# A three-part decoder layer on eight cores: the order of its feed-forward tiles, the path of the attention outputs, and the loading of the modulation weights

## The chip, the cores and the metric

One Trainium2 chip with eight cores. Each core works on two of the sixteen sequences, and the cores exchange nothing. The metric is the device time of the slowest core, in microseconds (us); the time of a kernel is the median of several runs.

## The reference

One layer of a decoder with three residual parts: a gated feed-forward (F1), a token mixer, and a second gated feed-forward (F2). Each part normalises its input, shifts and scales it, and multiplies its output by a gate; the nine vectors (three shifts, three scales, three gates) come from `silu(c) @ w_ada`, a matrix of 1024 x 9216.

```python
mod = (c_act @ w_ada[l] + b_ada[l]).reshape(B, N_MOD, D)[:, :, None, :]
sh1, sc1, g1, sh2, sc2, g2, sh3, sc3, g3 = [mod[:, j] for j in range(N_MOD)]
u = modulate(rmsnorm(h, ffn1_norm[l]), sh1, sc1)
h = h + 0.5 * g1 * swiglu(u, ffn1_w_gate[l], ffn1_w_up[l], ffn1_w_down[l])
u = modulate(rmsnorm(h, mix_norm[l]), sh2, sc2)
h = h + g2 * hybrid_mixer(u, ...)
u = modulate(rmsnorm(h, ffn2_norm[l]), sh3, sc3)
h = h + 0.5 * g3 * swiglu(u, ffn2_w_gate[l], ffn2_w_up[l], ffn2_w_down[l])
```

The mixer projects `u`, runs four heads of differential attention and four heads of latent attention (both causal), normalises the outputs (per head in the first group, over all 512 columns in the second), multiplies them by gains (`diff_subln`, `mla_out_norm`), puts them side by side (1024 columns) and multiplies by `w_out`. D is 1024, the inner width of a feed-forward 2816, a sequence 2048 tokens.

## The kernel before

**Tiles.** A core's 4096 tokens are cut into eight tiles (t = 0 to 7) of 512 tokens, four for each sequence. The residual `h` of a tile is [128 features, 8 groups, 512 tokens] in f32; two tiles are in SBUF at a time (`h0`, `h1`), the others wait in DRAM (`s_h`). A feed-forward of a tile is `gate_up` (L718), 11 steps `fp` of two 128-wide columns of gate and up, each 4 x 8 matmuls of 128 x 512, and `down` (L756), 176 matmuls. Tiles 0 and 1 do F1 together (the joint stage, `gate_up(0, hook_j, joint=True)` and `down_first`), so that each weight loaded serves both; the matmuls of tile 1 read `mix` there, those of tile 0 `uF`.

**Weights.** `Ring.load` (L544) hands out six buffers `wf` in turn, 512 KB each in bf16. The first use of a weight loads f32 from DRAM by a casting DMA issued on GpSimd (POOL) and SyncE (SP) writes the bf16 copy back (`s_gu`, `s_dn`, `s_out`); each later use is one DMA issued on SP. A load waits until PE has done with the buffer's old content. The modulation weights (`w_ada`, 36 pieces of 512 KB in bf16, four for each of the nine vectors) pass through the same ring once. `ada(m, bank)` (L603) loads the four pieces of vector m one behind the other and does 16 matmuls with two columns for each (`psall<-cab,wf`); `derive(m)` makes the vector from them. It is called from hooks at the end of a step `fp`: in the joint stage for m = 4, 3 and 2 at fp 2, 5 and 8, later for m = 5, 6, 7 and 8 by the table `extra` (L1093). `convert` (L772) loads the gate and up weights of F2 ahead, by the table `ahead`.

**Mixer.** `attention(t)` (L911) leaves the outputs of the first four heads in f32 in `uM` (`onat`) and those of the others in bf16 in `lat` (`onatm`). At its end VectorE (DVE) multiplies each of the eight heads by its reciprocal norm into a buffer `bt`, PE turns it by four transposes (`psall<-cm,bt`, 128 x 128, 32 for a tile), and ScalarE (ACT) copies it with the gain into `oT`, [128, 8 heads, 512 tokens]. `out_proj(t)` (L1004) multiplies `w_out` with `oT` and adds to `h`. There is one `oT`, so tile t's output projection stands ahead of the end of mixer t + 1.

**Order.** The program is written as segments that carry a virtual time, one unit for each feed-forward. `Graph.schedule` (L153) lays out the whole program by estimated costs: on each engine, of what is ready it takes what has the earliest virtual time. This fixes one order for each engine, and the engines run it in order, waiting on semaphores. The mixers are spread over the units by the table `mixers`. The units 2 to 15 are F1 of tiles 2, 3, 4, then F2.0, F1.5, F2.1, F1.6, F2.2, F1.7, and F2 of tiles 3 to 7 (L1086).

In the trace most instructions have the line L313, that of a helper; so the rows are read by tile names: `uF`, `actv`, `mix` and `wf` are those of a feed-forward, `uM` and `wm` of the mixer's projections, `pt`, `qm` and `mix` of attention, `cab` and `modT` of modulation, `oT` of the output projection.

## Time and profile before

| | us |
|---|---|
| median of the three runs | 2885.83 |
| the three runs | 2877.9, 2885.83, 3078.88 |
| span of the profiled execution, slowest core (core 5) | 2873.0 |
| span of its fastest core (core 6) | 2844.9 |
| PE busy in it | 2703.4 (94%) |
| DVE, ACT, POOL busy | 1548.8, 1195.1, 601.3 |

The span runs from the first to the last instruction of a core; of the profiled execution this alone is known. It lies 4.9 us below the lowest run and 12.8 us below the median. A matmul is pipelined, and its busy time overlaps that of the next; so the time from one to the next is what it costs, and idle time of PE is what is left of a stretch.

### The profile page before, as it was taken

What the parts mean: (1) busy time and instruction counts of PE and PEld (TensorE: products, weight loads), DVE (VectorE), ACT (ScalarE), POOL (GpSimd) and SP (SyncE); (2) the same over time, 40 slices, a digit from 0 to 9 for tenths busy, and PEclk for the clock granted to TensorE, in tenths of its full rate; (3) what the DMA queues carried; (4) which work ended last, traced back from release to release, by engine and by line L of the source; (5) the groups of instructions that cost most, each with busy time, mean ns of one, the idle gap of its engine ahead of it and who ended that gap; (6) DMA issues with size and microseconds to landing.
All of it is one profiled execution on the core that took longest, in us unless ns stands there. A gap on an engine that the chain in (4) does not pass through costs nothing.

```text
span 2873.0 us, 39752 instructions; the slowest of 8 cores (2844.9 to 2873.0 us)
## 1 busy us (share of the span) xinstructions
PE 2703.4 (94%) x15649; PEld 1346.0 (47%) x15649; DVE 1548.8 (54%) x3005; ACT 1195.1 (42%) x1970; POOL 601.3 (21%) x565
## 2 busy tenths in 40 slices
PE   3989889799989989999999999999999999999998
PEld 1444344444544445544554544545444554455443
DVE  2432665956556535466434456877558457543543
ACT  3210423533634245442544651534463574466411
POOL 1111221412034220250203311060230221220110
PEclk8999999999999999999999999999999999999999
DMA  9788977887986795464444546557355445344353
GB/s 206 143 148 205 250 176 223 215 260 220 247 212 217 176 220 198 140 229 147 153 165 138 196 141 208 170 166 235 115 185 185 134 138 209 106 136 168 118 188 112
DMA packets 150763, 517.09 MB, mean 180 GB/s; under 512 B 15536, under 2 KB 32304, under 8 KB 141104
## 3 DMA queue, kind: packets, MB, share of 16 engines
q1 hardware_dynamic: 133296, 453.39, 48.0%
q0 software_dynamic: 17280, 61.15, 13.7%
q8 instruction: 124, 2.03, 0.3%
q14 instruction: 63, 0.52, 0.1%
HBM read 479.89 MB, written 95.73 MB: 200 GB/s over the span
## 4 chain that ended last, share of the span: by engine, by line
PE 77%; DVE 11%; DMA 8%; ACT 2%; issue 1%; POOL 1%; SPq 0%; DVEq 0%; POOLq 0%
PE psall L313 77%; DVE mt L313 2%; DVE bt L313 1%; DVE nt L313 1%; DVE h L313 1%; DMA mix<-w_ada 1%; DMA wf<-w_dn 1%; DMA mt<-pos 1%; DMA wf<-w_gu 1%; DMA s_dn<-wf 1%; DVE pt L313 1%; DVE junk L313 1%; DMA h<-xT 1%; DMA wf<-s_gu 1%; DVE mix L313 1%
## 5 line engine op out<-in xcount | busy, mean ns | idle before, releaser
L313 PE MATMUL psall<-uF,wf 128*128 128x512 bf16 x5280 | 1429.8, 384 | 36.7 <-DMA wf<-w_gu 13.7
L313 PEld LDWEIGHTS psall<-uF,wf 128*128 128x128 bf16 x5280 | 507.4, 99 | 563.3 <-issue 48.1
L313 ACT ACTIVATE pt<-psall 128x512 bf16<-128x512 f32 (+3 forms) x896 | 488.2, 559 | 510.5 <-PE psall L313 507.5
L313 PE MATMUL psall<-actv,wf 128*128 128x512 bf16 x2640 | 693.2, 380 | 5.8 <-DMA wf<-w_dn 5.5
L313 DVE SCALAR_TENSOR_TENSOR ft<-ft,psall 128x512 f32<-128x512 f32 x352 | 240.1, 684 | 417.9 <-ACT ft L313 417.2
L313 ACT ACTIVATE ft<-psall 128x512 f32<-128x512 f32 x352 | 209.5, 596 | 591.2 <-PE psall L313 588.2
L313 PEld LDWEIGHTS psall<-actv,wf 128*128 128x128 bf16 x2640 | 251.4, 98 | 258.9 <-DMA wf<-w_dn 7.8
L313 PE MATMUL psall<-mix,pt 128*128 128x129 bf16 x3264 | 340.0, 221 | 25.9 <-DVE pt L313 18.9
L313 PEld LDWEIGHTS psall<-mix,pt 128*128 128x128 bf16 x3264 | 251.6, 98 | 222.4 <-DVE pt L313 35.3
L313 DVE SCALAR_TENSOR_TENSOR h<-psall,SC,h 128x512 f32<-128x512 f32 x192 | 143.3, 748 | 371.9 <-PE psall L313 371.6
L313 DVE TENSOR_TENSOR actv<-ft,psall 128x512 bf16<-128x512 f32 x330 | 225.8, 684 | 182.2 <-PE psall L313 179.9
L313 PE MATMUL psall<-uM,wm 128*128 128x512 bf16 x896 | 295.6, 386 | 7.7 <-ACT uM L313 4.7
L313 POOL TENSOR_TENSOR sq<-h 128x512 f32<-128x512 f32 x175 | 193.5, 1112 | 419.6 <-DVE h L313 403.3
L313 POOL TENSOR_TENSOR ac<-h 128x512 f32<-128x512 f32 x25 | 29.1, 1164 | 926.3 <-DVE h L313 785.2
L313 PE MATMUL psall<-mix 128*128 128x512 bf16 (+1 forms) x576 | 209.7, 370 | 1.3 <-ACT mix L313 1.2
L313 POOL TENSOR_TENSOR ac<-ac,sq 128x512 f32<-128x512 f32 x150 | 202.2, 1348 | 9.1
L313 DVE TENSOR_TENSOR nt<-h,rs 128x512 f32<-128x512 f32 x192 | 148.2, 793 | 30.5 <-ACT rs L313 20.7
L313 PEld LDWEIGHTS psall<-uM,wm 128*128 128x128 bf16 x896 | 88.2, 99 | 118.6 <-issue 8.9
L313 ACT ACT_TABLE_LOAD x108 | 138.6, 1283 | 2.8 <-PEq L361 1.1
L313 PE MATMUL psall<-oT,wf 128*128 128x512 bf16 x512 | 125.4, 383 | 4.7 <-DMA wf<-w_out 3.3
L313 PE MATMUL psall<-wm,uM 128*128 128x256 bf16 x512 | 124.4, 273 | 0.0
L313 PE MATMUL psall<-mix,wf 128*128 128x512 bf16 x528 | 121.7, 383 | 0.0
(98 smaller groups left out, 2044.5 us busy)
## 6 DMA issues: line engine op xcount, KB each, us to landing
wf<-s_gu SPq DMA_DIRECT2D x307, 512.0 KB, 4.9
wf<-s_dn SPq DMA_DIRECT2D x104, 512.0 KB, 3.8
wm<-s_in SPq DMA_DIRECT2D x63, 512.0 KB, 4.9
wf<-w_gu POOLq DMA_DIRECT2D x44, 512.0 KB, 10.4
s_gu<-wf SPq DMA_DIRECT2D x44, 512.0 KB, 9.0
wf<-s_dn SPq DMA_DIRECT2D x52, 384.0 KB, 4.1
s_h<-h SPq DMA_DIRECT2D x16, 1024.0 KB, 7.7
h<-s_h SPq DMA_DIRECT2D x16, 1024.0 KB, 7.6
```

The costliest lines, as they stand in the source:

```text
L313: ins = getattr(eng, o.fn)(**o.kw)
```

## The change

There are three parts.

1. All of F1 is put ahead of F2: the units 2 to 7 are F1 of tiles 2 to 7, the units 8 to 15 F2 of tiles 0 to 7. The mixers get new places: the last ends at 14.1 and not at 14.6.
2. The normalised attention outputs are stored to DRAM in bf16 (`s_o`), 512 KB for each group of heads, by SP. `out_proj` loads them with two DMAs that turn them (`dma_start_transpose`, also on SP). The transposes on PE and the copies on ACT are gone. The gain moves into the output weights: `scale_out` multiplies a piece of `w_out` on DVE, eight operations of 128 x 256, once after its first load. The second group's normalisation is done in place, one operation for each 128 tokens.
3. The modulation weights are loaded one piece at a time: in the joint stage two pieces at fp 0 and one at each later fp, later one piece at fp 0, 3, 6 and 9 of F1.3 to F1.6. `convert` runs at fp 1, 4, 7 and 10 of F1.3 to F1.7.

```diff
+    s_o = scratch("s_o", [NT, 512, 1024], BF16)
-        oTR = [Res(f"oT{h}") for h in range(8)]
+        oTR = [Res(f"oT{h}") for h in range(2)]
-        btmp = Rot([tile(f"bt{i}", [128, 512], BF16) for i in range(4)])
+        onb, onbR = tile("onb", [128, 4, 4, 128], BF16)
...
                     G.dma("pool", f"{self.name}c{i}", 128 * cols * 4, w=[res], after=after, out=buf[:, 0:cols], in_=src[:, 0:cols])
+                    if fix:
+                        fix(buf, res)
...
+        def scale_out(buf, res):
+            for k in range(8):
+                g = gsm[:, 0:1] if k < 4 else gsm[:, 2 + k:3 + k]
+                TS(wv(buf)[:, k, :], wv(buf)[:, k, :], g, None, ALU.mult, r=[res, gsmR], w=[res])
...
-        def ada(m, bank, bufs=None):
+        def ada(m, bank, bufs=None, pieces=range(4)):
-            for j in range(4 * m, 4 * m + 4):
+            for j in [4 * m + i for i in pieces]:
...
-            for h in range(8):
-                ob, obR = btmp.next()
-                o3 = ob[:].rearrange("p (q d) -> p q d", q=4)
-                if h < 4:
-                    TT(o3, onat[:, h, :, :], orr[:, h * 4:h * 4 + 4].unsqueeze(2).broadcast_to([128, 4, 128]), ALU.mult, [uMR[2 * h], uMR[2 * h + 1], orrR], [obR])
-                    g = gsm[:, 0:1]
-                else:
-                    TT(o3, onatm[:, :, h - 4, :], orr[:, 16:20].unsqueeze(2).broadcast_to([128, 4, 128]), ALU.mult, latR[0:4] + [orrR], [obR])
-                    g = gsm[:, 6 + h - 4:7 + h - 4]
-                bk = mb.next()
-                psb = PS[bk].bitcast(BF16)
-                for q in range(4):
-                    G.op("pe", "transpose", 57.0, r=[obR, cmR], w=[PR[bk]], out=psb[:, q * 128:(q + 1) * 128], in_=ob[:, q * 128:(q + 1) * 128], identity=ident)
-                ACTI(oT[:, h, :], psb[:, 0:512], AF.Identity, [PR[bk], gsmR], [oTR[h]], ps=True, scale=g)
+            so = s_o[t].rearrange("(q p) n -> p q n", p=128)
+            for h in range(4):
+                TT(onb[:, :, h, :], onat[:, h, :, :], orr[:, h * 4:h * 4 + 4].unsqueeze(2).broadcast_to([128, 4, 128]), ALU.mult, [uMR[2 * h], uMR[2 * h + 1], orrR], [onbR])
+            G.dma("sp", "os0", 524288, r=[onbR], w=[s_oR[t][0]], out=so[:, :, 0:512], in_=onb[:].rearrange("p q h d -> p q (h d)"))
+            for q in range(4):
+                v = onatm[:, q, :, :].rearrange("p h d -> p (h d)")
+                TS(v, v, orr[:, 16 + q:17 + q], None, ALU.mult, r=latR[0:4] + [orrR], w=latR[0:4])
+            G.dma("sp", "os1", 524288, r=latR[0:4], w=[s_oR[t][1]], out=so[:, :, 512:1024], in_=onatm.rearrange("p q h d -> p q (h d)"))

         def out_proj(t, s):
             b = t // 4
+            for i in range(2):
+                G.dma("sp", f"ol{i}", 524288, r=[s_oR[t][i]], w=[oTR[i]], fn="dma_start_transpose", out=oT[:, 4 * i:4 * i + 4, :], in_=s_o[t][:, 512 * i:512 * i + 512])
             for j in range(4):
-                buf, res = wf.load(w_out[j], s_out[j], ("out", j))
+                buf, res = wf.load(w_out[j], s_out[j], ("out", j), fix=scale_out)
...
+        mods = [(m, i) for m in (2, 4, 3, 5, 7, 6, 8) for i in range(4)]
+        def next_mod(bank):
+            m, i = mods.pop(0)
+            ada(m, bank, pieces=(i,))
+            if i == 3:
+                derive(m)
         def hook_j(fp):
-            m = {2: 4, 5: 3, 8: 2}.get(fp)
-            if m:
-                ada(m, jb)
-                derive(m)
+            for _ in range(2 if fp == 0 else 1):
+                next_mod(jb)
...
-        order = [(1, 2), (1, 3), (1, 4)]
-        for t in range(3):
-            order += [(2, t), (1, t + 5)]
-        order += [(2, t) for t in range(3, 8)]
+        order = [(1, t) for t in range(2, 8)] + [(2, t) for t in range(8)]
-        mixers = [(0, 2.0, 3.1), (1, 3.1, 4.7), (2, 4.7, 6.9), (3, 6.9, 9.5), (4, 9.5, 10.75), (5, 10.75, 12.0), (6, 12.0, 13.15), (7, 13.15, 14.6)]
+        mixers = [(0, 2.0, 3.1), (1, 3.1, 4.4), (2, 4.4, 6.1), (3, 6.1, 8.1), (4, 8.1, 9.1), (5, 9.1, 10.4), (6, 10.4, 12.1), (7, 12.1, 14.1)]
...
+                if 3 <= x <= 6 and fp % 3 == 0:
+                    next_mod(fb)
+                elif 3 <= x <= 7 and fp % 3 == 1:
+                    convert([rest.pop(0)])
```

What this moves in the engines' orders is shown at three places. The first is PE in the joint stage, around the second of the three modulation vectors before. `cab,wf` are the modulation matmuls, `uF,wf` and `mix,wf` those of gate and up for tiles 0 and 1. Before:

```order
L313 MATMUL psall<-uF,wf 128x512 x16
L313 MATMUL psall<-mix,wf 128x512 x16
L313 MATMUL psall<-cab,wf 128x2 x64
L313 MATMUL psall<-uF,wf 128x512 x8
L313 MATMUL psall<-mix,wf 128x512 x8
L313 MATMUL psall<-uF,wf 128x512 x9
```

In the changed program, in the same stage:

```order
L313 MATMUL psall<-cab,wf 128x2 x16
L313 MATMUL psall<-uF,wf 128x512 x16
L313 MATMUL psall<-mix,wf 128x512 x16
L313 MATMUL psall<-uF,wf 128x512 x16
L313 MATMUL psall<-mix,wf 128x512 x16
L313 MATMUL psall<-cab,wf 128x2 x16
```

The 64 modulation matmuls in a row, four buffers of the ring, have become 16 for each step `fp`, one buffer.

The second place is PE at the end of mixer 0, within gate and up of F1.3. `mix,pt` are the last matmuls of attention, `cm,bt` the transposes, `uM,wm` the first projections of mixer 1. Before:

```order
L313 MATMUL psall<-mix,pt 128x129
L313 MATMUL psall<-uF,wf 128x512 x35
L313 MATMUL psall<-cab,wf 128x2 x48
L313 MATMUL psall<-cm,bt 128x128 x16
L313 MATMUL psall<-cab,wf 128x2 x15
L313 MATMUL psall<-cm,bt 128x128 x4
L313 MATMUL psall<-cab,wf 128x2
L313 MATMUL psall<-cm,bt 128x128 x12
L313 MATMUL psall<-uF,wf 128x512 x44
L313 MATMUL psall<-uM,wm 128x512 x35
```

Now:

```order
L313 MATMUL psall<-uF,wf 128x512
L313 MATMUL psall<-mix,pt 128x129
L313 MATMUL psall<-uF,wf 128x512 x62
L313 MATMUL psall<-cab,wf 128x2 x16
L313 MATMUL psall<-uF,wf 128x512 x39
L313 MATMUL psall<-uM,wm 128x512 x46
```

The transposes are gone from PE, and one piece of modulation stands where a whole vector stood; between attention and the next mixer there are only long runs of gate and up.

The third place is the queue of SP at the end of mixer 0. `s_u` holds the mixer inputs in DRAM, `s_gu` the gate and up weights, `onb` and `lat` the attention outputs. Before:

```order
L313 DMA h<-xT 128x2048 x2
L313 DMA s_u<-actv 128x4096
L313 DMA wf<-s_gu 128x2048 x3
L313 DMA uM<-s_u 128x4096
L313 DMA wf<-s_gu 128x2048
L313 DMA s_gu<-wf 128x2048
```

Now:

```order
L313 DMA s_u<-actv 128x4096
L313 DMA wf<-s_gu 128x2048 x2
L313 DMA s_o<-onb 128x4x512
L313 DMA uM<-s_u 128x4096
L313 DMA wf<-s_gu 128x2048 x2
L313 DMA s_o<-lat 128x4x512
L313 DMA s_gu<-wf 128x2048
L313 DMA_TRANSPOSE oT<-s_o 128x4x512
L313 DMA wf<-s_gu 128x2048
L313 DMA wm<-s_in 128x2048
L313 DMA_TRANSPOSE oT<-s_o 128x4x512
L313 DMA wf<-s_gu 128x2048
```

Two stores and two turning loads for each tile now stand between weight loads; each turning load waits at the head of the queue for the landing of its store.

## Rows read from the trace of the kernel before

**Rows 1.** Cores of the profiled execution: span and mean granted clock.

```profile
core 5: 2873.0 us, clock 0.980
core 6: 2844.9 us, clock 0.988
```

**Rows 2.** Busy us, share of the span and instructions of each engine, from the page.

```profile
PE 2703.4 (94%) x15649; PEld 1346.0 (47%) x15649; DVE 1548.8 (54%) x3005; ACT 1195.1 (42%) x1970; POOL 601.3 (21%) x565
```

**Rows 3.** What PE waited for: us in total, times, longest.

```profile
PE psall L313 <- DVE pt L313: 18.9, 22, 4.4
PE psall L313 <- DMA wf<-w_gu: 13.7, 3, 5.0
PE psall L313 <- DVE bt L313: 12.3, 13, 3.3
PE psall L313 <- DMA wf<-w_ada: 7.9, 3, 4.4
PE psall L313 <- DMA wf<-w_out: 3.3, 2, 2.8
```

**Rows 4.** PE in time, the joint stage's first modulation vector: start, us.

```profile
101.98 1.74 PE L313 MATMUL psall<-cab,wf 128*128 128x2 bf16 x64
```

**Rows 5.** Stretches: us, PE, PEld, DVE, ACT, POOL busy, PE clock, DMA share, GB/s.

```profile
102.00:114.00 12.00, 8.03 (x87) 4.17 (x86) 2.83 (x10) 1.19 (x2) 2.64 (x5) 0.86 0.95 139
150.00:164.00 14.00, 9.26 (x90) 4.58 (x88) 3.06 (x10) 1.20 (x2) 2.92 (x6) 0.76 0.87 114
200.00:216.00 16.00, 10.99 (x96) 5.29 (x95) 3.65 (x10) 1.39 (x3) 3.17 (x6) 0.79 0.92 130
108.00:150.00 42.00, 42.00 (x189) 18.76 (x188) 15.24 (x23) 7.16 (x12) 2.37 (x5) 0.96 0.90 181
216.00:288.00 72.00, 72.00 (x335) 32.58 (x334) 17.82 (x25) 4.84 (x8) 8.80 (x11) 1.00 0.83 206
396.00:404.00 8.00, 4.39 (x31) 1.98 (x30) 5.16 (x11) 0.00 (x0) 0.93 (x1) 0.82 1.03 218
556.00:580.00 24.00, 11.94 (x117) 7.14 (x115) 19.48 (x18) 8.26 (x13) 19.82 (x17) 0.64 1.02 303
744.00:756.00 12.00, 9.03 (x113) 5.18 (x112) 5.58 (x24) 4.35 (x9) 0.53 (x1) 1.00 1.03 323
1296.00:1872.00 576.00, 570.87 (x3326) 289.55 (x3325) 319.75 (x642) 257.35 (x429) 102.14 (x88) 1.00 0.50 164
1920.00:2520.00 600.00, 586.07 (x3531) 302.64 (x3529) 378.52 (x752) 293.42 (x494) 120.76 (x101) 1.00 0.50 163
```

**Rows 6.** PE in time at the end of mixer 0.

```profile
562.60 0.59 PE L313 MATMUL psall<-cab,wf 128*128 128x2 bf16 x16 [4.37 <-DMA wf<-w_ada]
...
572.45 0.58 PE L313 MATMUL psall<-cm,bt 128*128 128x128 bf16 x4 [3.27 <-DVE bt L313]
```

**Rows 7.** PE in time at the end of mixer 1.

```profile
846.72 0.22 PE L313 MATMUL psall<-cm,bt 128*128 128x128 bf16 x1
846.77 0.38 PE L313 MATMUL psall<-oT,wf 128*128 128x512 bf16 x1
```

**Rows 8.** DVE in time at the end of mixer 0.

```profile
557.46 6.69 DVE L313 TENSOR_TENSOR bt<-uM,orr 128x512 bf16<-128x512 f32 x4
564.07 9.90 DVE L313 TENSOR_TENSOR bt<-lat,orr 128x512 bf16<-128x512 bf16 x4
```

**Rows 9.** Groups of instructions: count, busy us, mean ns, idle before.

```profile
L313 PE MATMUL psall<-cm,bt 128*128 128x128 bf16 x256 | 28.7, 230 | 13.4 <-DVE bt L313 12.3 <-DVE modT L313 1.1
L313 DVE TENSOR_SCALAR mt<-mt 128x512 f32<-128x512 f32 x24 | 12.4, 537 | 0.1
```

**Rows 10.** DMA issues: count, KB each, median us to landing.

```profile
wf<-s_gu SPq DMA_DIRECT2D x307, 512.0 KB, 4.9
wf<-w_gu POOLq DMA_DIRECT2D x44, 512.0 KB, 10.4
actv<-w_ada POOLq DMA_DIRECT2D x4, 512.0 KB, 17.9
```

More of the change, by code:

```diff
@@ L110, in _link, with dma @@
             s.append(o)
-    def dma(self, eng, stream, nbytes, r=(), w=(), after=None, **kw):
-        o = Op(len(self.ops), eng, "dma_start", kw, 950.0 if eng == "pool" else 60.0)
+    def dma(self, eng, stream, nbytes, r=(), w=(), after=None, fn="dma_start", **kw):
+        o = Op(len(self.ops), eng, fn, kw, 950.0 if eng == "pool" else 60.0)
         o.dma = True
@@ L542, in __init__, with load @@
                 self.i = 0
-            def load(self, src, scr, key, cols=2048, reuse=True, after=None):
+            def load(self, src, scr, key, cols=2048, reuse=True, after=None, fix=None):
                 i = self.i % len(self.bufs)
@@ L792, in build @@
         s_uR = [Res(f"su{t}") for t in range(NT)]
+        s_oR = [[Res(f"so{t}_{i}") for i in range(2)] for t in range(NT)]
         def spill(t, s):
@@ L1011, in out_proj @@
                     for h in range(8):
-                        MM(bk, PS[bk], wv(buf)[:, h, c * 128:(c + 1) * 128], oT[:, h, :], h == 0, h == 7, [res, oTR[h]])
+                        MM(bk, PS[bk], wv(buf)[:, h, c * 128:(c + 1) * 128], oT[:, h, :], h == 0, h == 7, [res, oTR[h // 4]])
                     evac(STT(H[s][:, m, :], PS[bk], SC[:, 1, 2, b, m:m + 1], H[s][:, m, :], ALU.mult, ALU.add, [PR[bk], scR[1][2], HR[s][m]], [HR[s][m]]))
@@ L1083, in n1 @@
                 apply_norm(s, 0, t // 4, st, uF, uFR, ntmp)
-        order = [(1, 2), (1, 3), (1, 4)]
-        for t in range(3):
-            order += [(2, t), (1, t + 5)]
-        order += [(2, t) for t in range(3, 8)]
+        order = [(1, t) for t in range(2, 8)] + [(2, t) for t in range(8)]
         order = [(f, t, n % 2) for n, (f, t) in enumerate(order)]
-        mixers = [(0, 2.0, 3.1), (1, 3.1, 4.7), (2, 4.7, 6.9), (3, 6.9, 9.5), (4, 9.5, 10.75), (5, 10.75, 12.0), (6, 12.0, 13.15), (7, 13.15, 14.6)]
+        mixers = [(0, 2.0, 3.1), (1, 3.1, 4.4), (2, 4.4, 6.1), (3, 6.1, 8.1), (4, 8.1, 9.1), (5, 9.1, 10.4), (6, 10.4, 12.1), (7, 12.1, 14.1)]
         rest = [("gu", a, b) for a in range(11) for b in range(2)]
-        extra = {(2, 2): 5, (3, 2): 6, (4, 2): 7, (5, 7): 8}
-        ahead = {2: (5, 7, 9), 3: (0, 1, 3, 4, 5, 6, 7, 8, 9, 10), 4: (0, 4, 5, 6, 7, 8, 9, 10)}
         def hook_f(x):
             def hook(fp):
-                if fp in ahead.get(x, ()):
+                if 3 <= x <= 6 and fp % 3 == 0:
+                    next_mod(fb)
+                elif 3 <= x <= 7 and fp % 3 == 1:
                     convert([rest.pop(0)])
-                m = extra.get((x, fp))
-                if m:
-                    ada(m, fb)
-                    derive(m)
             return hook
```

## The prediction

> **What bounds the kernel now.** I first read the cores: the slowest took 2873.0 us at a mean granted clock of 0.980, the fastest 2844.9 us at 0.988, with the same program [rows 1]. So part of the time is a lower clock of TensorE, and where the clock falls belongs to the question. Then the page: PE is busy 2703.4 of 2873.0 us, the others 54% at most [rows 2]. A gain must come from work taken off PE, from its idle time, or from the stretches at the lower clock. What PE waited for is a list of small items [rows 3]: 18.9 us for masked attention weights (`pt`), 13.7 for gate and up weights at their first load, 12.3 for the attention outputs to be turned (`bt`), 7.9 for modulation weights. Last I asked for stretches. In the second half PE is idle 5.1 us in 576 and 13.9 in 600; so most of its 169.6 us of idle time lies before that, and a good part of it beside modulation weights [rows 5].
>
> As a scale: with nothing in its way PE does 335 wide matmuls in 72 us, 0.215 us each; 64 modulation matmuls take 1.74 us [rows 4, 5]. One weight buffer serves 16 wide matmuls, 3.44 us; the five others of the ring are 17.2 us of PE's work ahead.
>
> **The change part by part, modulation in the joint stage.** Before, four pieces in a row take four of the six buffers. When PE reaches them, the next gate and up weights have no buffer until the step before is done; their load takes 10.4 us to land [rows 10], the modulation matmuls cover 1.74 us of it [rows 4], and PE stands for the rest; the three waits for `w_gu` sum to 13.7 [rows 3]. The granted clock then falls: 0.86, 0.76 and 0.79 in the three stretches, part of each at 1.2 GHz. What each lost by count: 87 matmuls less 64 are 23 wide ones, 4.9 + 1.7 = 6.7 of 12 us, lost 5.3; 90 give 26, 7.3 of 14, lost 6.7; 96 give 32, 8.6 of 16, lost 7.4 [rows 5]. Sum 19.4 us. With one piece for each step the ring holds two whole steps, and a load has a step's 64 matmuls, 13.8 us, to land in. I take the whole as saved, and give 2 us back for the DMA queues: their share was 0.90 while PE ran free [rows 5]. Bounds of this part: 0 to 19.4.
>
> **Modulation later.** Vector m = 5 in F1.2 leaves PE idle 8.00 - 4.39 = 3.6 us around 400; the fourth piece of m = 7 and the weights behind it 3.0 us around 750 [rows 5]. At the end of mixer 0 two troubles meet: pieces of m = 6 that land late (4.37 us for one) and transposes that wait for DVE (3.27 for one) [rows 6], and the clock is 0.64. By count: 117 matmuls, 64 of modulation, 32 transposes, 21 wide: 4.5 + 1.7 + 1.8 = 8.0 of 24 us, lost 16.0 [rows 5]. Sum 22.6 us. The 16 pieces still come, singly, in F1.3 to F1.6. They keep between nothing and all of this; I put 3 us, as each has a whole third of gate and up to be loaded in.
>
> **Attention outputs.** The 256 transposes leave PE. Each is started 0.05 to 0.06 us ahead of the next matmul [rows 7], so 256 x 0.055 = 14.1 us; the busy time of the group, 28.7, is the upper bound [rows 9]. The waits for `bt` go: 12.3 less the 3.3 already counted at mixer 0, 9.0 us [rows 3, 6]. What is late next there is nothing of PE's: behind the last attention matmuls stand long runs of gate and up, and the output projection comes later. The copies on ACT I count as nothing: it is busy 42% of the span [rows 2], and no wait for `oT` stands among PE's longer ones.
>
> On DVE four of the eight multiplications remain as they are and four become narrower in form. At mixer 0 the eight took 6.69 + 9.90 us [rows 8] while GpSimd was busy 19.82 of 24 us [rows 5]; the new ones stand in the same place, and the evacuations of gate and up queue behind them. I charge 3 us, between 0 and the 16.6 that they took.
>
> The gains move into `w_out`: four pieces x eight operations of 128 x 256. The trace has no such form; between nothing (hidden) and 32 x 0.54 = 17.2 us, by the operation of 128 x 512 in f32 [rows 9]. PE waited 3.3 us for `w_out` at first load [rows 3]; that stays, and I add 3 us for the first piece's eight operations.
>
> Sixteen stores and sixteen turning DMAs of 512 KB join SP's queue. The stores look like the other 512 KB stores. The trace shows no turning DMA. Nearest is the plain load of 512 KB, 4.9 us to landing; a far one is a load of 512 KB in the crowd at the start of the kernel, 17.9 [rows 10]. Except for the last tiles each is issued about a unit ahead of its use. What counts is how long SP is held: behind it wait the weight loads, and PE has 17.2 us in hand. Each turning DMA also waits for its store to land. By the nearest row, twice 4.9 us fits into 17.2; I charge 2 us, bounds 0 to the price of the third rival.
>
> The Trainium skill speaks against this step. Its page "VectorE: DVE Perf Modes", section "The three transpose paths", gives 1309 ns for a 128 x 128 block by DMA and advises TensorE where PSUM will do. Worked out from that page as an estimate, 16 blocks one after another are 20.9 us for each DMA, and the sum would be some 200 us more, a little beyond the third rival. Its page "Advanced Engine Details and Errata", section "X-Bar Transpose (TRN2)", says that on this chip such DMAs are as fast as plain ones; by it the sum stays as it is. No run here shows either yet.
>
> **Order of the units.** It moves work and adds none: the same 14 units, spills and loads. The cold loads of F2's down weights move from unit 5 to unit 8 with attention beside them in both. I put it at 0; between the idle shares of the two late stretches, 0.9% and 2.3% [rows 5], it could give or take 1.4% of some 1500 us, 21 us at most.
>
> **The sum.** 19.4 + 22.6 + 14.1 + 9.0 = 65.1 us off; 2 + 3 + 3 + 3 + 2 = 13 us on: 52 us less. From the span of the profiled execution 2873.0 - 52 = 2821. That span lies 4.9 us under the lowest run and 12.8 us under the median; with the middle of these, 9 us, a timed run should show 2830 us. Against 2885.83 this is 1.9% less. About 2% is what a measurement of this kernel can tell from no change.
>
> **Rivals.** First, *new waits take the old places* (a smaller gain). For it: in the joint stage the DMA engines were already at 0.90 while PE ran; the same loads in a stage that is 19 us shorter need more than that. Against it: before, ten loads came in three steps, now nine, and 0.90 was held with PE running free. Then the joint part gives half and the single pieces keep half: 52 - 9.7 - 8.3 = 34 us, 2848 us.
>
> Second, *the spread of attention gives more*. For it: the late stretch, where mixers 5 to 7 were packed into 1.15 to 1.45 units each, idles 2.3% against 0.9% [rows 5], and the 18.9 us of waits for `pt` belong to attention; the last two mixers now get 1.7 and 2.0 units. Against it: most of those waits are single matmuls at the diagonal and don't care for density. At the bound, 52 + 21 = 73 us: 2809 us.
>
> Third, *SP is held by the turning DMAs* (slower). If SP can issue nothing while one runs, a tile's pair holds it twice its length, and the ring runs dry after 17.2 us. The gain of 52 us is eaten when each of eight pairs overruns by 6.5 us, so from 11.9 us for each. At 17.9 us, the far row [rows 10], the overrun is 35.8 - 17.2 = 18.6 us, eight times 149 us: 2830 + 149 = 2979 us. For it: the queue is in order and there is no row for the operation. Against it: an ordinary DMA of that size lands in 4.9 us.
>
> **How the numbers follow.** The forecast has 0.55, the first rival 0.22, the second 0.14, the third 0.09. The forecast's own range is 2812 to 2848 by the bounds of its charges, and about 0.55 of it lies below 2828, the 2% mark. So faster by over 2%: 0.30 + 0.14 = 0.44; slower: 0.09; within: 0.47. The range 2795 to 2868 reaches past the second rival and the first; outside it are the third rival and the tails, 0.2.
>
> **What would show it.** In the changed profile: no wait for `w_gu` of 4 to 5 us in the joint stage, and a granted clock of 1.00 between 70 and 280 us; no row for `bt`, and `w_ada` waits under 3 us; the stretch at the end of mixer 0 at a clock near 1; output projections that do not wait for `oT`. A turning DMA should land within some 10 us. Wrong would be long waits for `s_gu` just behind turning DMAs (third rival), or as much idle time for `w_ada`, `w_gu` or DVE as before (first).

## The result, and the profile of the changed kernel

| | before | after |
|---|---|---|
| median of eight runs each, us | 2878.94 | 2865.29 |
| lowest, us | 2873.02 | 2855.62 |
| span of the profiled execution, slowest core, us | 2873.0 | 2854.1 |

The ratio of the times is 0.9954, 95% interval 0.9934 to 0.9974: some 13 us less, where 52 were forecast. (Every ratio here leaves out executions in which a die ran at a clearly lower clock, and every mean span below, a mean over cores and executions, takes only dies with a mean clock of 0.979 or more.) The profiled execution was the fastest of the eight, 2855.62 us. The median lies 11.2 us above its span, so the 9 us that the forecast put on for that were about right, and the miss is in the kernel.

The cores and the busy times, to be read against [rows 1, 2]:

```profile
core 5: 2841.1 us, clock 0.981
core 7: 2854.1 us, clock 0.983
```
```profile
PE 2683.4 (94%) x15393; PEld 1329.9 (47%) x15393; DVE 1554.8 (54%) x3037; ACT 1173.1 (41%) x1924; POOL 600.7 (21%) x565
```

PE has 256 instructions and 20 us of busy time less. It still waits, under other names [rows 3]. What PE waited for, core 7 (us in total, times, longest):

```profile
PE psall L313 <- DVE ft L313: 20.0, 13, 7.1
PE psall L313 <- DVE pt L313: 17.1, 19, 4.1
PE psall L313 <- DMA wf<-s_gu: 11.1, 5, 4.0
PE psall L313 <- DMA wf<-w_dn: 11.1, 4, 6.3
PE psall L313 <- ACT uF L313: 10.0, 4, 7.2
...
PE psall L313 <- DMA wf<-w_gu: 3.6, 1, 3.6
```

`bt` and `w_ada` (into the ring) are gone and `w_gu` fell from 13.7 to 3.6, as forecast; `w_out` is gone too, which the forecast had left standing. `ft`, `s_gu`, `w_dn` and `uF` have grown by 5 to 6 us each (core 5 before: 14.4, 6.2, 5.5 and 4.7).

Three stretches (us, PE, PEld, DVE, ACT, POOL busy, PE clock, DMA share, GB/s): the joint stage, its end, and what stands behind it. Before (core 5), then after (core 7):

```profile
76.00:216.00 140.00, 126.28 (x724) 58.46 (x722) 50.21 (x88) 22.04 (x37) 15.86 (x30) 0.94 0.81 150
...
288.00:432.00 144.00, 119.87 (x573) 52.55 (x572) 90.31 (x146) 48.40 (x74) 37.52 (x42) 0.92 0.83 211
```
```profile
76.00:216.00 140.00, 140.00 (x778) 65.36 (x777) 56.67 (x94) 24.52 (x42) 15.29 (x29) 1.00 0.94 172
216.00:288.00 72.00, 70.16 (x340) 31.90 (x339) 20.38 (x29) 6.43 (x11) 10.39 (x14) 1.00 0.86 196
288.00:432.00 144.00, 118.34 (x494) 50.77 (x492) 92.36 (x127) 46.99 (x72) 32.63 (x31) 0.88 0.69 193
```

In the joint stage the three lumps (a vector's four pieces in a row) are gone: PE never idles and the clock is 1.00. From 288 to 432 us PE does 494 matmuls where it did 573, but 64 of those were the narrow ones of a modulation vector that now comes later; it does as many matmuls of 512 columns as before (458 and 459) in the same time, at a clock of 0.88 against 0.92. So the stage was won, and behind it PE got no more done than before.

The operations that the old trace did not have, as groups (count, busy us, mean ns, idle before) and as DMA issues (median us to landing), against [rows 9, 10]:

```profile
L313 DVE TENSOR_SCALAR wf<-wf,con 128x256 bf16<-128x256 bf16 x32 | 9.0, 281 | 3.2 <-DMA wf<-w_out 2.6
```
```profile
wf<-s_gu SPq DMA_DIRECT2D x306, 512.0 KB, 4.9
wf<-w_gu POOLq DMA_DIRECT2D x44, 512.0 KB, 8.7
s_o<-onb SPq DMA_DIRECT2D x8, 512.0 KB, 5.5
oT<-s_o SPq DMA_TRANSPOSE x16, 6.6
```

A turning DMA lands after 6.6 us in the median, 1.7 more than a plain load.

**A ledger of lost time.** Waits alone don't show where time goes, since a low clock and slow restarts cost too. So for every matmul I take the time to the start of the next, less its columns at 2.4 GHz (at least 64 columns for the narrow ones: 64 of them took 1.74 us [rows 4], 27 ns each). What is left is lost time of PE. Summed by stretches of the trace and averaged over the eight cores (standard error 0.4 to 2.5 us for a stretch below 1728, some 4 for the last):

```
us from:     first   76   216   432   576   864  1152  1584  1728
        to:     76  216   432   576   864  1152  1584  1728   end   sum
before        28.7 17.9  37.0  30.5  28.2  17.3  21.4   5.0  58.5 244.5
after         32.9  2.1  43.5  23.4  24.7  26.2  24.1  21.8  45.3 244.0
```

Only differences between kernels are read from this. The level holds some 16 us that aren't lost: two cores' traces lack 301 or 302 records of matmuls, in either kernel. And it is one execution of each: in the eight of the changed kernel the mean over the cores went from 2846.3 to 2856.7 us, so sums of two single traces tell kernels apart to some 5 us.

The lost time is the same to half a microsecond (229.2 and 227.8 us on the six cores with complete records). What is shorter is the counted work: 256 x 128 columns are 13.7 us, and the last matmul starts 13.8 us earlier (2849.1 and 2835.3 us, mean of the cores). All that the change won on waits, it gave back. The mean spans agree: 2851.6 us, 14 less than the 2866 of the kernel before. Won: 15.8 us in the joint stage, 7.1 and 3.5 in the two stretches around the ends of mixers 0 and 1, 13.2 in the last. Lost: 4.2 in the opening, 6.5 behind the joint stage, and from 864 to 1728, where the units are others than before, 8.9 (now F1.5 and the beginning of F1.6), 2.7 and 16.8 (now the first use of F2's down weights, in F2.0 from 1569 us; before it stood at 1014, in the 17.3).

### The profile page after: what moved, and what is told of

Read it like the earlier page. It is cut to its first block, busy times and chain, and to the rows that moved or that the text cites. A ratio compares the mean times of both kernels' runs of the same rounds, so it can differ in the third digit from the quotient of the medians.

```text
span 2854.1 us, 39266 instructions; the slowest of 8 cores (2841.1 to 2854.1 us)
## 1 busy us (share of the span) xinstructions
PE 2683.4 (94%) x15393; PEld 1329.9 (47%) x15393; DVE 1554.8 (54%) x3037; ACT 1173.1 (41%) x1924; POOL 600.7 (21%) x565
## 4 chain that ended last, share of the span: by engine, by line
PE 75%; DVE 11%; DMA 7%; ACT 2%; POOL 1%; issue 1%; SPq 1%; DVEq 0%; POOLq 0%
PE psall L313 75%; DVE mt L313 3%; DMA h<-xT 2%; DVE nt L313 2%; SPq L313 1%; DVE h L313 1%; DMA mix<-w_ada 1%; DMA wf<-s_gu 1%; DMA wf<-w_dn 1%; DMA uM<-s_u 1%; DVE lat L313 1%; DMA mt<-pos 1%; DVE pt L313 1%; DVE mix L313 1%; DVE onb L313 1%
## 5 line engine op out<-in xcount | busy, mean ns | idle before, releaser
L313 PE MATMUL psall<-uF,wf 128*128 128x512 bf16 x5280 | 1364.9, 383 | 45.5 <-DVE ft L313 18.7
L313 PE MATMUL psall<-actv,wf 128*128 128x512 bf16 x2640 | 703.4, 381 | 11.1 <-DMA wf<-w_dn 11.1
L313 PE MATMUL psall<-mix,pt 128*128 128x129 bf16 x3264 | 335.5, 221 | 25.5 <-DVE pt L313 16.3
L313 PE MATMUL psall<-uM,wm 128*128 128x512 bf16 x896 | 271.2, 391 | 12.2 <-DMA uM<-s_u 4.7
L313 PE MATMUL psall<-mix 128*128 128x512 bf16 x576 | 209.6, 368 | 5.2 <-ACT mix L313 3.4
L313 POOL TENSOR_TENSOR ac<-h 128x512 f32<-128x512 f32 x25 | 28.8, 1152 | 579.6 <-DVE h L313 541.5
L313 ACT ACTIVATE mix<-psall 128x256 bf16<-128x256 f32 (+2 forms) x128 | 62.7, 490 | 180.3 <-PE psall L313 179.5
L313 PE MATMUL psall<-wm,uM 128*128 128x256 bf16 x512 | 131.2, 277 | 1.3 <-DVE mt L313 1.3
```

Of the source, the lines that this page charges most:

```text
L313: ins = getattr(eng, o.fn)(**o.kw)
```

## Experiments

Each ratio is to the kernel before, run beside it on the same chip, with its 95% interval. The kernels went to the chip in five groups (j1, c1, b1, a1; bc1, ab1, plain, pet; sqd, dnc, dbl, opn; late, jl, sq0, sqj; lm, lmo), not all on one chip; between groups a ratio carries more than its interval. So small differences are read by stretch from the ledgers, one execution each, and in all from the mean spans, in which the kernel before differs by only 1.7 us between the groups (standard errors 0.4 to 1.4 us; of the kernel before beside the changed kernel no cores' spans are known; b1 has no die within the bound):

```
before, by group  2865.1  2866.8  2866.2  2865.3  2865.6
changed kernel    2851.6
j1  2859.7   c1    2857.8   a1   2878.6   bc1  2869.4   ab1 2851.0
dbl 2857.8   plain 2846.1   late 2844.5   pet  2860.1
sqd 2838.7   sq0   2840.4   opn  2848.2   jl   2843.3   dnc 2851.9
sqj 2828.9   lm    2833.3   lmo  2826.6
```

### The parts alone

j1: before, with single pieces in the joint stage only.

```diff
-            m = {2: 4, 5: 3, 8: 2}.get(fp)
-            if m:
-                ada(m, jb)
-                derive(m)
+            for _ in range(2 if fp == 0 else 1):
+                next_mod(jb)
```

> The kernel before, with the modulation pieces one at a time in the joint stage alone (vectors 5 to 8 still come as lumps of four). Prediction's step: 17 us less (19.4 less 2 for the DMA queues). Theory 'the order of the units eats the gain': the same, about -17. Theory 'the single pieces only move the wait' (the stage behind the joint one gives it back): 0 to -5, with the lost time in 290 to 376 us larger than the 33 us of before.

c1: j1, and vectors 5, 7, 6 and 8 singly at fp 0, 3, 6, 9 of F1.2, F1.3, F1.4, F2.0.

```diff
-                m = extra.get((x, fp))
-                if m:
-                    ada(m, fb)
-                    derive(m)
+                if 2 <= x <= 5 and fp % 3 == 0:
+                    next_mod(fb)
```

> The kernel before, with all modulation pieces one at a time (four each in F1.2, F1.3, F1.4, F2.0), order and output path unchanged. Prediction's steps: 17.4 + 19.6 = 37 us less. Theory 'the order of the units eats the gain': the same 37. Theory 'the single pieces only move the wait': the later part gives nothing, so no faster than the kernel with the joint stage alone changed, 0 to -17.

b1: before, with part 2 of the change (outputs through DRAM, turning DMAs, gains in `w_out`). bc1: c1 and b1 together.

```diff
-                bk = mb.next()
...
-                ACTI(oT[:, h, :], psb[:, 0:512], AF.Identity, [PR[bk], gsmR], [oTR[h]], ps=True, scale=g)
+            G.dma("sp", "os0", 524288, r=[onbR], w=[s_oR[t][0]], out=so[:, :, 0:512], in_=onb[:].rearrange("p q h d -> p q (h d)"))
```

> The kernel before, with the attention outputs stored to DRAM and loaded by turning DMAs, gains in w_out; order and lumps unchanged. Prediction's step: 14.1 + 9.0 off, 8 on: 15 us less. Theory 'SP is held by the turning DMAs' (82.6 us of SP in all in the changed kernel's trace): this part alone is slower, up to +24 us, if it alone eats 39 us. Theory 'the order of the units eats the gain': -15.

> The kernel before, with single modulation pieces and with the outputs through DRAM, in the order of before. If the parts add up as measured alone (single pieces about -20, outputs about +20): as fast as before. If the turning DMAs cost by SP's queue wherever they stand: some 20 us slower than the single pieces alone. If the outputs through DRAM were free but for the last tile (12 us wait for oT, because mixer 7 ends at 14.6): -5 to -12.

a1: before, with the new `order` and `mixers`. ab1: the changed kernel with lumps as before, in the joint stage and later.

```diff
-        order = [(1, 2), (1, 3), (1, 4)]
-        for t in range(3):
-            order += [(2, t), (1, t + 5)]
-        order += [(2, t) for t in range(3, 8)]
+        order = [(1, t) for t in range(2, 8)] + [(2, t) for t in range(8)]
```

> The kernel before, with the new order of units and the new places of the mixers; lumps, conversions (units 2 to 4) and the transposes on TensorE unchanged. Prediction's step: 0 (bounds -21 to +21). Theory 'the order of the units eats the gain': up to +39 us (the forecast's 52 less the 13 measured). Theories 'SP is held' and 'the single pieces only move the wait': 0.

> The changed kernel with the modulation weights in lumps of four, as before. Theory 'the single pieces give the gain that there is': as slow as before or slower (-13 + 20 = +7 us against before). Theory 'the single pieces only move the wait': as the changed kernel, -13.

Measured: j1 0.9957 (0.9920 to 0.9995); c1 0.9914 (0.9873 to 0.9955); a1 1.0045 (1.0006 to 1.0084); bc1 0.9977 (0.9944 to 1.0009); ab1 0.9935 (0.9903 to 0.9967). b1 has no interval; with a bound of 0.96 for the clock its cores took 2894.2 us in the mean and those of the kernel before 2872.1, 22 us less. The ledgers (of b1 cores 0 to 3; the 22 us of a1 and ab1 in the joint stage are above 17.9 by two cores each that lost 33):

```
us from:     first   76   216   432   576   864  1152  1584  1728
        to:     76  216   432   576   864  1152  1584  1728   end   sum
j1            33.1  2.1  43.0  31.2  31.7  19.7  21.4   4.8  59.4 246.5
c1            33.0  2.1  42.5  23.0  33.5  21.8  21.4   5.0  60.1 242.6
b1            28.4 18.3  39.2  29.1  39.5  17.7  23.4   5.6  82.4 283.6
bc1           32.7  2.1  39.9  29.0  33.0  14.2  24.7   4.7  84.4 264.8
a1            28.8 22.2  41.7  27.5  27.8  10.6  30.5   7.7  76.3 273.2
ab1           28.1 21.8  39.5  23.9  25.5  19.2  22.5  22.9  46.9 250.5
```

What follows. The joint stage wins 15.8 us in j1 as in the changed kernel; 4.4 come back before 76 us and 6.0 behind it, and by mean span j1 is 5.4 us faster than before. The later single pieces are read from c1 against j1: they win 8.2 us between 432 and 576 and lose 1.8 and 2.1 in the stretches behind; by mean span 1.9 us are left. The theory "the single pieces only move the wait" holds for most of either gain.

ab1 shows where the forecast missed. Parts 1 and 2 with lumps are 15.8 us faster than before by mean span; the forecast's terms for them come to 15.1 (14.1 + 9.0 off, 8 on). Part 3, forecast at 37, adds nothing to that: 2851.0 and 2851.6.

The parts don't add. Outputs through DRAM in the old order cost some 20 us (some 10 beside single pieces: bc1 and c1, each against its group's kernel before), the new order with transposes on PE costs 13 (0.45%), and each is cured by the other. In b1 mixer 7 ends at 14.6, just ahead of the last output projection, and there is nothing left to cover store and turning. PE in time, b1, core 0:

```profile
2684.62 2.97 PE L313 MATMUL psall<-uF,wf 128*128 128x512 bf16 x13
2699.91 12.36 PE L313 MATMUL psall<-oT,wf 128*128 128x512 bf16 x48 [12.32 <-DMA oT<-s_o]
```

In the last stretch b1 loses 24 us more than the kernel before. This wait is 12.3 of them; `uM` and `wm`, other loads that SP issues, are 9.5 where they were 0.4 (core 0). With the new places of the mixers (the last ends at 14.1) the changed kernel has no wait for `oT`. In a1 there is one `oT`, and tile 0's output projection now stands in unit 7; tile 1's transposes must wait for it. PE in time, a1, core 5:

```profile
1215.69 1.89 PE L313 MATMUL psall<-oT,wf 128*128 128x512 bf16 x8
1218.71 3.62 PE L313 MATMUL psall<-oT,wf 128*128 128x512 bf16 x16
1223.03 8.58 PE L313 MATMUL psall<-oT,wf 128*128 128x512 bf16 x39
1231.45 0.39 PE L313 MATMUL psall<-cm,bt 128*128 128x128 bf16 x4
```

Before, tile 1's transposes ended at 858 us; here they begin at 1231, and the mixers behind it are pressed together (a1's last stretch loses 76.3, the changed kernel's 45.3). So it is the copy in DRAM that spares the new order this wait; neither part can be priced alone.

### The turning DMAs

plain: plain loads of the same size, the turning left out. dbl: each turning DMA twice. late: each pair waits for the first matmul of the unit in which its output projection stands. pet: PE turns, ScalarE copies, the store holds turned outputs and the load is plain.

```diff
-w=[oTR[i]], fn="dma_start_transpose", out=oT[:, 4 * i:4 * i + 4, :], in_=s_o[t][:, 512 * i:512 * i + 512])
+w=[oTR[i]], out=oT[:, 4 * i:4 * i + 4, :], in_=s_o[t][:, 512 * i:512 * i + 512].rearrange("(q p) n -> p q n", p=128))
```

> The changed kernel with plain loads of the same 512 KB in place of the sixteen turning DMAs; the turning is left out, so the output projection multiplies outputs that are not turned. Theory 'SP is held by the turning DMAs': clearly faster than the changed kernel, 10 to 30 us (-23 to -43 against before), and the 12 us more that PE loses at the cold down weights (1580 to 1660 us) go back to some 12 of 21. Theory 'the order of the units eats the gain': within 5 us of the changed kernel.

```diff
-            for i in range(2):
+            for i in (0, 0, 1, 1):
                 G.dma("sp", f"ol{i}", 524288, r=[s_oR[t][i]], w=[oTR[i]], fn="dma_start_transpose", ...)
```

> The changed kernel with each turning DMA issued twice, one behind the other. Theory 'SP is held by the turning DMAs' (82.6 us of SP's time in the trace): 5 to 20 us slower than the changed kernel. Theory 'what they hold is covered by the ring' (with plain loads the cores' mean span was 3 us shorter): 0 to 4 us slower.

```diff
                 gate_up(f - 1, hook_f(n + 2))
+                mark = [o for o in G.ops[k0:] if o.fn == "matmul"][0]
...
-w=[oTR[i]], fn="dma_start_transpose",
+w=[oTR[i]], after=mark, fn="dma_start_transpose",
```

> The changed kernel, with each pair of turning DMAs held back until PE has begun the unit in which its output projection stands, so that no pair stands among the loads of F2.0's cold down weights. Theory 'the turning DMAs cost there and nowhere else' (doubling them added 11 us between 1584 and 1728 us and next to nothing elsewhere): the loss of 21.8 us in that stretch falls by 3 to 9 us, and the time by as much. Theory 'the cold down weights are paced by the DMA engines, whatever SP does': 0 to 2 us.

```diff
+                            G.op("pe", "transpose", 57.0, r=srcR + [cmR], w=[PR[bk]], out=psb[:, o:o + 128], in_=src[:, q, h, :], identity=ident)
+                    ACTI(flat[:, g * 1024:(g + 1) * 1024], PS[bk].bitcast(BF16)[:, 0:1024], AF.Identity, [PR[bk]], srcR, ps=True)
```

> The changed kernel with the turning on TensorE (256 transposes, 64 copies on ScalarE), stored already turned to DRAM and loaded by plain DMAs. By the price of the transposes (256 x 0.055 = 14 us) and the waits for VectorE (9 us): 14 to 23 us slower than the changed kernel, so -0 to +10 against before. Theory 'SP is held by the turning DMAs': what is lost on TensorE is won on SP, within 5 us of the changed kernel.

Measured: plain 0.9893 (0.9849 to 0.9937); dbl 1.0009 (0.9988 to 1.0030); late 0.9912 (0.9877 to 0.9948); pet 0.9922 (0.9895 to 0.9949). By mean span plain is 5.5 us and late 7.1 us below the changed kernel, dbl 6.2 and pet 8.5 above it. Lost time between 1584 and 1728 us, where F2.0 loads its down weights for the first time: 21.8 in the changed kernel, 19.0 in plain, 33.0 in dbl, 16.8 in late, 21.6 in pet; elsewhere dbl loses 5.0 more in all, late 2.7. SP's queue at that place in the changed kernel, core 7:

```profile
1574.29 22.91 SPq L313 DMA_TRANSPOSE oT<-s_o  x2
1597.29 1.91 SPq L313 DMA_DIRECT2D s_dn<-wf  x3
```

One pair holds SP 22.9 us; in plain the sixteen loads hold it 0.4 us each in the median, 6.9 us at most in all on any core. Behind it stand the stores of the converted weights; the ring's buffers come free only with them, and so the cold loads (the first ones, f32 through GpSimd) start late. PE in time in the same stretch:

```profile
1593.90 7.90 PE L313 MATMUL psall<-actv,wf 128*128 128x512 bf16 x28 [2.73 <-DMA wf<-w_dn]
1613.81 1.89 PE L313 MATMUL psall<-actv,wf 128*128 128x512 bf16 x4 [6.28 <-DMA wf<-w_dn]
```

Averaged over the cores, PE waits 8.7 us for `w_dn` there; with plain loads 2.4, with the pairs moved 1.0. (Waits by name aren't the price: pet waits 0.2 us for it and loses as much in the stretch.) The mechanism of the third rival is real, mainly at one place of eight, for some 3 to 5 us by the ledger and 5.5 to 7.1 by mean span. The other pairs stand among bf16 loads, where the ring covers them nearly (doubled, they cost 5.0 us in all). The sixteen hold SP 82.6 us in all in this trace (1.7 to 14.7 each, median 3.9; a plain load's issue holds it 0.3).

The Trainium skill's page "VectorE: DVE Perf Modes", section "The three transpose paths", gives 1309 ns for a block of 128 x 128 by DMA; here 6.6 us for 16 blocks are 0.41 us for each, store not counted, so its price for a single block doesn't carry over to a 512 KB transfer. Its page "Advanced Engine Details and Errata", section "X-Bar Transpose (TRN2)", calls such DMAs as fast as regular ones: nearer, with 6.6 against 4.9 us to landing.

pet has 13.4 us of counted work and 5.7 of lost time more than the changed kernel in the traces. The ratios hide it, as the kernel before took 2893.3 us in the mean beside pet and 2878.0 beside the changed kernel; by mean span pet is 8.5 us slower. That is what turning by DMA is worth here against TensorE, less than the 14 to 23 expected.

### The stretch behind the joint stage

sqd: GpSimd's squares for the next tile's norm wait for step fp 4 in F1.2 to F1.6. sq0: in F1.2 alone. opn: the joint stage's second piece stands at fp 9.

```diff
                         sums = squares(hsrcs(nxt[2]), acct, sqt, accr)
+                        held = G.ops[k0]
...
                 gate_up(f - 1, hook_f(n + 2))
+            if sums:
+                G._dep(held, [o for o in G.ops[k0:] if o.fn == "matmul"][128], "raw")
```

> The changed kernel, with the GpSimd squares for the next tile's norm in F1.2 to F1.6 held back until step fp 4 of gate and up. Theory 'GpSimd's squares run beside VectorE's end of the mixers and stretch it': the loss of 41.7 us between 288 and 432 us falls by some 6, that around 549 us (a wait of 7 us for VectorE's ft) goes, VectorE's 128x512 operations of 5 us there become short; 8 to 12 us less than the changed kernel. Theory 'the stage behind the joint one is paced by the DMA engines' (share 1.00 from 300 to 340 us): as the changed kernel, within 4 us.

```diff
-            if sums:
+            if sums and n == 0:
```

> The changed kernel with the GpSimd squares held back in F1.2 alone. Holding them in F1.2 to F1.6 took 12.6 us off between 288 and 432 us and put 5.4 us on between 432 and 576 us. If the 5.4 us come from the squares held back in F1.3 (end of mixer 0): they go, and this is some 5 us faster than holding all. If the loads that were late before are met sooner: they stay.

```diff
-            for _ in range(2 if fp == 0 else 1):
+            for _ in range(2 if fp == 9 else 1):
```

> The changed kernel with the second modulation piece of fp 0 in the joint stage moved to fp 9. Theory 'the piece more in the opening costs the 4.4 us by which single pieces lose there' (28.7 to 33.1 us before 76 us): the loss before 76 us falls by 2 to 4 us, and so does the time. Theory 'the opening is paced by all that is loaded there': no change.

Measured: sqd 0.9927 (0.9911 to 0.9943); sq0 0.9917 (0.9880 to 0.9954); opn 0.9962 (0.9942 to 0.9981).

```
us from:     first   76   216   432   576   864  1152  1584  1728
        to:     76  216   432   576   864  1152  1584  1728   end   sum
sqd           33.0  2.1  30.9  28.8  19.2  27.6  27.8  20.8  46.6 236.8
sq0           32.8  2.1  31.7  25.2  23.1  26.7  27.7  21.5  46.8 237.7
opn           28.9  2.3  45.6  23.8  25.2  27.6  24.1  24.0  46.8 248.2
```

The stretch from 216 to 432 loses 43.5 us in the changed kernel and 30.9 with the squares held, less than before the change (37.0). VectorE in time there, changed kernel, core 7:

```profile
342.29 0.67 DVE L313 TENSOR_TENSOR mt<-tab,psall 128x512 f32<-128x512 bf16 x1
342.89 2.60 DVE L313 TENSOR_TENSOR nt<-h,rs 128x512 f32<-128x512 f32 x2
345.41 5.12 DVE L313 TENSOR_TENSOR mix<-mt 64x512 bf16<-64x512 f32 x1
...
351.08 5.08 DVE L313 TENSOR_TENSOR nt<-h,rs 128x512 f32<-128x512 f32 x2
356.19 0.69 DVE L313 TENSOR_TENSOR mix<-mt 64x512 bf16<-64x512 f32 x1
```

An addition that takes 0.69 us alone (356.19, GpSimd's run over) takes 5.12 while GpSimd squares beside it:

```profile
345.50 1.27 POOL L313 TENSOR_TENSOR ac<-ac,sq 128x512 f32<-128x512 f32 x1
346.72 2.03 POOL L313 TENSOR_TENSOR sq<-h 128x512 f32<-128x512 f32 x2
348.72 1.25 POOL L313 TENSOR_TENSOR ac<-ac,sq 128x512 f32<-128x512 f32 x1
349.92 0.59 POOL L313 DMA_DIRECT2D wm<-w_in  x1
```

It ends at 350.5, when GpSimd has left its run of squares to issue a DMA. The Trainium skill's page "SBUF — State Buffer", section "Who interferes with whom", says that a VectorE instruction with two inputs in SBUF contends with a GpSimd instruction that reads SBUF, and that one of them blocks. The trace agrees: `mix<-mt` and `nt<-h,rs` are stretched, `mt<-tab,psall`, which has one input in PSUM, keeps its 0.67 us.

`nt` is the norm that F1.2 waits for. PE in time, changed kernel, core 7:

```profile
347.65 1.65 PE L313 MATMUL psall<-wm,uM 128*128 128x256 bf16 x9
356.46 1.46 PE L313 MATMUL psall<-uF,wf 128*128 128x512 bf16 x3 [7.17 <-ACT uF L313]
...
368.86 3.36 PE L313 MATMUL psall<-uF,wf 128*128 128x512 bf16 x8 [3.51 <-DVE ft L313]
```

and with the squares held, sqd, core 7:

```profile
347.75 1.28 DVE L313 TENSOR_TENSOR nt<-h,rs 128x512 f32<-128x512 f32 x2
```
```profile
343.14 1.15 PE L313 MATMUL psall<-wm,uM 128*128 128x256 bf16 x9
...
354.25 18.00 PE L313 MATMUL psall<-uF,wf 128*128 128x512 bf16 x69 [3.39 <-DVE ft L313]
```

F1.2's long run of matmuls begins 14.6 us earlier (its first 6 us at a granted clock of 0.50, then 0.98 to 1.00). The theory that the DMA engines alone pace this stretch falls. Half or more is kept: the ledgers' sums are 7.2 (sqd) and 6.3 us (sq0) below the changed kernel's, with 3.7 and 3.6 us come back between 1152 and 1584; the mean spans are 12.9 and 11.2 below. Which of the later squares are held makes no difference: what sqd loses more between 432 and 576 (28.8 against 25.2) it has less in the next stretch (19.2 against 23.1).

In the kernel before, GpSimd's queue is held by a modulation piece that waits for PE, in the midst of the squares, so that part of them runs later. GpSimd in time, before, core 0:

```profile
364.51 0.59 POOL L313 DMA_DIRECT2D wf<-w_ada  x1 [12.29 <-PE psall L313]
```

The changed kernel has no piece in F1.2, and the squares run through at once. But j1 has it and loses 43.0 too; so this is not the whole cause, and why j1 pays there stays open.

opn takes 4.0 us off the opening, as expected of the second piece. The slowest core is not faster than that of the changed kernel: between 216 and 432 and between 1584 and 1728 the trace loses 2 us more each, about what one execution differs from another. By mean span 3.4 us of it are kept.

### Where the pieces stand

jl: the changed kernel, lumps outside the joint stage (fp 2 of F1.2, F1.3, F1.4, fp 7 of F1.5). dnc: the twelve F2 down weights converted ahead, at fp 2, 5, 8 of F1.4 to F1.7.

```diff
-                if 3 <= x <= 6 and fp % 3 == 0:
-                    next_mod(fb)
+                m = {(2, 2): 5, (3, 2): 6, (4, 2): 7, (5, 7): 8}.get((x, fp))
+                if m:
+                    ada(m, fb)
+                    derive(m)
```

> The changed kernel with single modulation pieces in the joint stage only; vectors 5 to 8 come as lumps of four, as before. Theory 'single pieces outside the joint stage only move the wait' (lumps lost 68.7 us between 432 and 1152 us with the lumps, 74.3 with single pieces): as fast as the changed kernel or up to 6 us faster. The prediction's step for the later pieces (19.6 us): 20 us slower than the changed kernel.

```diff
+                elif 4 <= x <= 7 and fp % 3 == 2:
+                    convert([cold.pop(0)])
```

> The changed kernel, with the down weights of F2 converted ahead too (twelve pieces, one each at fp 2, 5 and 8 of F1.4 to F1.7), so that F2.0 loads them in bf16. Theory 'the new order pays at the cold down weights': the loss of 21.8 us between 1584 and 1728 us falls to some 5, and 12 to 16 us are won if the twelve loads cost nothing in F1.4 to F1.7. Theory 'the DMA engines give back what is taken': what goes there comes back between 576 and 1152 us, within 5 us of the changed kernel.

Measured: jl 0.9916 (0.9873 to 0.9960). The prediction's 20 us for the later single pieces are not there; by mean span jl, with lumps, is 8.3 us faster than the changed kernel. From 216 to 1584 us, where the pieces stand in both, jl loses 138.7 and the changed kernel 141.9; where the other 5 us lie isn't shown. The joint stage's single pieces, jl against ab1, win 7.7 us by mean span. dnc 0.9968 (0.9957 to 0.9979): at the down weights 12.3 us lost instead of 21.8, and between 864 and 1152 us, in F1.5 and F1.6, 38.3 instead of 26.2. The 9.5 us won are paid with 12.1 where the loads now stand, and the mean span is that of the changed kernel.

### All together

sqj: sqd, late and jl in one. lm: sqj with vector 5's lump moved out of F1.2 (lumps at fp 2 of F1.3, F1.4 and F1.5 and fp 7 of F1.5). lmo: lm and opn.

```diff
-                m = {(2, 2): 5, (3, 2): 6, (4, 2): 7, (5, 7): 8}.get((x, fp))
+                m = {(3, 2): 5, (4, 2): 6, (5, 2): 7, (5, 7): 8}.get((x, fp))
```

> The changed kernel with three edits together: squares held back in F1.2 to F1.6, turning DMAs held back to their unit, lumps outside the joint stage. If the gains add up (7 + 3 to 9 + 0 to 6 us): 10 to 22 us faster than the changed kernel, some 25 to 35 us faster than before. If each gives its gain back to the next wait, as the change itself did: no more than the 7 us of the squares alone.

> The kernel with the three edits together (squares held back, turning DMAs held back, lumps outside the joint stage), with vector 5's lump moved out of F1.2: lumps in F1.3, F1.4 and two in F1.5. With a lump in F1.2 the stretch from 288 to 432 us lost 37.2 us, without one 29.1. If that is the lump's price: 4 to 8 us faster than the three edits together. If each gain is taken by the next wait: the same, within 3 us, with the loss between 432 and 864 us larger by as much.

> The same, and the second modulation piece of fp 0 in the joint stage at fp 9. Alone on the changed kernel this took 4 us off the opening and gave no time. If the opening's gain is kept once the stage behind it is less crowded: 4 us faster than without it. If it is given back: the same.

Measured: sqj 0.9852 (0.9773 to 0.9931); lm 0.9889 (0.9869 to 0.9909); lmo 0.9864 (0.9847 to 0.9880), 39 us less than before and clear of the changed kernel's interval.

```
us from:     first   76   216   432   576   864  1152  1584  1728
        to:     76  216   432   576   864  1152  1584  1728   end   sum
sqj           32.5  2.1  39.6  24.0  25.5  16.3  24.1  15.1  47.2 226.6
lm            33.4  2.1  32.0  28.6  26.1  25.5  22.6  17.1  47.7 235.0
lmo           28.9  2.1  31.3  25.7  26.0  24.5  24.1  14.9  46.7 224.1
```

The lump in F1.2 costs 7.6 us there (39.6 and 32.0); moved to F1.5 it costs 9.2 between 864 and 1152 (16.3 and 25.5). In these two places its price is about the same, and moving it gained nothing: by mean span lm is 4.4 us slower than sqj, where one expectation had it 4 to 8 us faster. What lmo waits for, core 5, shows it by name; the changed kernel has no row for it:

```profile
PE psall L313 <- DMA wf<-w_ada: 19.5, 5, 5.8
```

Most of the gains add up: by mean span sqd, late and jl win 28.3 us one by one and 22.7 in sqj, and the piece moved out of the opening another 6.7 (lmo against lm). The loads moved in dnc and lm win nothing.

## Why the prediction was wrong, step by step

- **Joint stage, "I take the whole as saved".** The waits and the clock were read rightly: 17.9 us of lost time became 2.1, the clock 1.00. The step that failed is to stop at the stage's end: the DMA pace, charged with 2 us there, cost nothing in it, but 4.2 us came back in the opening (a second piece at fp 0) and 6.5 behind it. Of 17.4 net, 5 remained (7.7 in the new order, jl against ab1).
- **Modulation later, 22.6 off and 3 on.** This step failed whole, and is the largest part of the miss: the single pieces won 1.9 us in the old order (c1 against j1) and cost 8.3 in the new one (jl against the changed kernel). The 16 us at the end of mixer 0 were only partly the pieces': between 432 and 576 us 7.1 were won, and VectorE's end of the mixer still stood beside GpSimd's squares (charged with 3). VectorE, then PE, changed kernel, core 7; one of the first group's four multiplications takes 5.45 us, another 1.28, and PE waits 7.05 for the evacuation behind it:

```profile
546.38 5.45 DVE L313 TENSOR_TENSOR onb<-uM,orr 128x512 bf16<-128x512 f32 x1
```
```profile
556.55 9.76 PE L313 MATMUL psall<-uF,wf 128*128 128x512 bf16 x36 [7.05 <-DVE ft L313]
```

- **Outputs, transposes 14.1.** Right: 13.7 us of counted work went, as much as the change won in all; pet, which puts them back, is 8.5 us slower.
- **Outputs, waits for `bt` 9.0.** They went; PE's waits for `ft`, which stands behind the same multiplications on VectorE, rose from 14.4 to 20.0 us.
- **The scaling of `w_out`, 3 us.** 32 operations of 281 ns, 9.0 us of VectorE; PE waited 0.5 us for them. Hidden.
- **Turning DMAs, 2 us.** Some 3 to 5 by the ledger, 5.5 to 7.1 by mean span, and not spread over the tiles but mainly at the one place where cold loads stand behind them. The third rival's mechanism was right, its price was not: at the other seven the ring had nearly enough in hand.
- **Order of the units, 0 within 21 either way.** As a sum over many places it cannot be priced alone: with the old output path it costs 13 us, with outputs through DRAM in the old order (bc1) the traces lose 20.8 us more than the changed kernel. The last stretch won 13.2 us, as the second rival said, though that the looser mixers did it is not shown apart from the transposes; the stretches from 864 to 1728 us gave 28.4 back.
- **The sum.** Parts 1 and 2 came out at 15.8 us for 15.1, in part by luck, since their terms missed in both directions; the miss is part 3, 37 forecast and nothing measured. The first rival, *new waits take the old places*, is what happened, and further than I let it go: not half of two steps, but the whole of the lost time. I had weighed it by the joint stage alone; it worked in the stages that I had not looked at. The 2% taken for the least that can be told from no change was too wide: the interval here tells 0.5%.

Open stay why the stretch behind the joint stage pays in j1, where all of the 8.3 us of the later single pieces lie, and how the 8.9 us more between 864 and 1152 divide between the order and the loads that now stand there.

## What to carry to other kernels

Where one engine is at 94% and its idle time is a list of small items, a gain in one stage is first of all an earlier start of the next: ask what the next stage waits for (here GpSimd beside VectorE, cold loads) and count the gain only if that moves too. Price a moved load by what it costs where it goes, not by what it cost where it stood; work that left the busiest engine and collisions taken away stayed won, and of the loads moved only the piece out of the opening and the lumps kept whole (opn, jl) did. A ledger of lost time by stretch, averaged over the cores, shows within some 2 us where a gain goes; what a change is worth in all takes the mean over many executions, since single ones of the same kernel differ by up to 10.

## What was not expected of the hardware

- A VectorE operation of 0.69 us, with two inputs in SBUF, took 5.12 us beside GpSimd's run of squares. With the squares held back, the run of matmuls that waited for it began 14.6 us earlier.
- A turning DMA of 512 KB holds the issuing queue 3.9 us in the median and 22.9 us for one pair; a plain load holds it 0.3 in the median, and 0.4 in the same places (plain); of the plain DMAs behind the pair a store held it up to 7.6.
- In one execution the eight cores, all with the same program, differ by 13 us in span (2841.1 to 2854.1) at clocks of 0.980 to 0.984.
